# Mixers of a three-branch block: order of the convolution's norm, rows of the mixed high halves, and the order of the output product

## The diff under test

The convolution's norm is taken up earlier and split in smaller steps: in the first layer both regions' `lnA` and `lnB` stand between gate units 0, 1, 2 and 3; the reciprocal is done in pieces of 128 columns (`lnR`) and scaling and SiLU (`lnS`) are steps of their own woven beside the gate's products. Rows 6 and 7 of the high halves lie in a tile of their own, `MXC`. The half products take rows 6, 7, 4, 5 in this order and are emptied by VectorE and ScalarE in turn. In the first layer, the context columns (group 0) of the first two units of `w_out`'s second part run ahead of the rest of the recurrence's steps. The stages of the output heads are woven more closely (0.85 for 1.02) and some stand earlier in the last round; the gates' preparation has six steps in place of five. In all products the order of the three matmuls is high by high, high by low, low by high.

```diff
+    def first_group(self, job, banks, stages):
+        tasks = self.ahead([job])
+        groups = job[8]["groups"]
+        for x in tasks[0:2]:
+            self.task({**x, "more": {**x["more"], "groups": groups[0:1]}}, banks)
+        self.rest(stages)
+        self.filled()
+        for x in tasks[0:2]:
+            self.task({**x, "more": {**x["more"], "groups": groups[1:]}}, banks)
+        self.rest_of(tasks, banks)
+
+    def rest_of(self, tasks, banks):
+        for x in tasks[2:]:
+            x["slab"], x["unit"] = self.slab(x["name"], x["l"], x["k0"], x["nk"], x["c0"], x["w"]), len(self.units)
+            self.unit(x)
+        for x in tasks[2:]:
+            self.task(x, banks)
+        self.flush()
...
+            if st == 5 and x == ("mA", 1):
+                out += [("mO", l, c) for c in late]
+                late = []
...
-    prep = o.begin([("mPrep", l, i) for i in range(5)], 5.0, -6.0)
+    prep = o.begin([("mPrep", l, i) for i in range(6)], 4.5, -6.0)
...
-    stages = o.begin(stages, [us * 1.22 / before] * before + [us * 1.02 / (len(stages) - before)] * (len(stages) - before))
-    for i, (t0, tn, _) in enumerate(oregs):
-        o.products([F(1536 + 256 * i, 128, "og", "evacA", go, j0=2 * i)])
-        o.run(o.piece("lnA", [], [o.bank()], ["evacV"], l=l, t0=t0, tn=tn, how="lnA"), [ALL8], 1.7)
-        o.products([F(1664 + 256 * i, 128, "og", "evacA", go, j0=2 * i + 1)])
-        o.run(o.piece("lnB", [], [o.bank()], ["evacA"], l=l, t0=t0, tn=tn, how="lnB"), [ALL8], 1.7)
-    if l:
-        o.products([F(1792, 256, "og", "evacA", go, j0=2)])
-    for j in range(4, 8):
+    stages = o.begin(stages, [us * 1.22 / before] * before + [us * 0.85 / (len(stages) - before)] * (len(stages) - before))
+    def ln(kind, by, t0, tn):
+        o.run(o.piece(kind, [], [o.bank()], [by], l=l, t0=t0, tn=tn, how=kind), [ALL8], 1.7)
+
+    def root(t0, tn):
+        return [("lnR", l, t0, a) for a in range(t0, t0 + tn, 128)] + [("lnS", l, t0, tn)]
+
+    def og(j):
+        o.products([F(1536 + 128 * j, 128, "og", "evacA", go, j0=j)])
+
+    og(0)
+    t0, tn, _ = oregs[0]
+    ln("lnA", "evacV", t0, tn)
+    og(1)
+    ln("lnB", "evacA", t0, tn)
+    roots = o.begin(root(t0, tn), 1.4)
+    if l == 0:
+        t0, tn, _ = oregs[1]
+        o.end(roots)
+        ln("lnA", "evacV", t0, tn)
+        og(2)
+        ln("lnB", "evacA", t0, tn)
+        roots = o.begin(root(t0, tn), 1.4)
+    else:
+        og(2)
+    og(3)
+    o.end(roots)
+    for j in (6, 7, 4, 5):
         o.step("mxSplit", l, j)
     tag = f"o{l}a"
-    o.products([("H", "w_out", l, 4, 0, D, "half", "evacV", {"groups": go, "x": "MX", "tag": tag, "k0": 4})])
-    o.rest(stages)
-    o.filled()
-    o.step("gains", l, (1, 2) if l == 0 else (1, 2, 3))
-    o.turn = 3
-    o.products([("H", "w_out", l, 0, 0, D, "out", "evacV", {"groups": go, "x": "MX", "tag": tag, "k0": 0})], (0, 1, 2, 3))
+    o.products([("H", "w_out", l, 4, 0, D, "half", None, {"groups": go, "x": "MX", "tag": tag, "k0": 4, "ks": (2, 3, 0, 1)})])
+    late = ("H", "w_out", l, 0, 0, D, "out", "evacV", {"groups": go, "x": "MX", "tag": tag, "k0": 0})
+    if l == 0:
+        o.step("gains", l, (1, 2))
+        o.first_group(late, (0, 1, 2, 3), stages)
+    else:
+        o.rest(stages)
+        o.step("gains", l, (1, 2, 3))
+        o.turn = 3
+        o.products([late], (0, 1, 2, 3))
...
+    MXC = at_ar("MXC", 31776, [128, 2, NT])
...
+    def mixed_hi(k):
+        return MXC[:, k - 6, :] if k > 5 else MXH[:, k, :]
...
                 e.matmul(out, hi[:, k, :], xh, start=k == order[0], stop=False)
-                e.matmul(out, lo[:, k, :], xh, start=False, stop=False)
-                i = e.matmul(out, hi[:, k, :], xl, start=False, stop=k == order[7])
+                e.matmul(out, hi[:, k, :], xl, start=False, stop=False)
+                i = e.matmul(out, lo[:, k, :], xh, start=False, stop=k == order[7])
...
-        def lnB(p, n):
-            l, t0, tn = p["l"], p["t0"], p["tn"]
+        def lnR(l, t0, a):
+            rs = LNRS[:, a - t0:a - t0 + 128]
+            e.wait_ge(*at("evacA", ("ln root", l, t0)))
+            e.reciprocal(rs, rs).then_inc(*up("evacV"))
+
+        def lnS(l, t0, tn):
             rs = LNRS[:, 0:tn]
-            e.wait_ge(*at("evacA", n))
-            e.reciprocal(rs, rs).then_inc(*up("evacV"))
             e.wait_ge(*now("evacV"))
...
+        def half(p, n):
+            if p["free"][p["banks"][0]] == "evacA":
+                e.wait_ge(*at("matmuls", n))
+                e.activation(cols(p, OUT[:, p["jj"], :]), bank(p), ACT.Copy).then_inc(*up("evacA", n, ("half", p["l"], p["jj"], p["g0"])))
```

More of the change, by code:

```diff
@@ L158, in __init__ @@
         self.sums, self.loaded = [], []
+        self.halves = {}
         self.credit, self.period = 0.0, 7.0
@@ L525, in task @@
                 elif kind == "H":
-                    self.run(p, [(0, 1), (2, 3)], gn / 512 * 2.8)
+                    ks = more.get("ks", (0, 1, 2, 3))
+                    self.run(p, [ks[0:2], ks[2:4]], gn / 512 * 2.8)
                 else:
@@ L529, in task @@
                 self.last[how, l, who, more.get("dst")] = p
+                if how == "half":
+                    self.halves[l, x["jj"] + j // 128, g0] = who
                 if how in ("out", "out2", "roped", "few", "vheads") or how == "plus" and more["c"] == 3 or how == "gateY" and more["br"] == 2:
@@ L1055, in operands @@
             if p["x"] == "MX":
-                return MXH[:, k, :], MXL[:, k, :]
+                return mixed_hi(k), MXL[:, k, :]
             if p["x"] == "HR":
@@ L1144, in N @@
                 e.matmul(out, hi[:, k, :], xh, start=k == 0, stop=False)
-                e.matmul(out, lo[:, k, :], xh, start=False, stop=False)
-                i = e.matmul(out, hi[:, k, :], xl, start=False, stop=k == 3)
+                e.matmul(out, hi[:, k, :], xl, start=False, stop=False)
+                i = e.matmul(out, lo[:, k, :], xh, start=False, stop=k == 3)
                 if k == 3:
@@ L1155, in H @@
             out = PB[p["banks"][0]][:, 0:gn]
+            order = p.get("ks", (0, 1, 2, 3))
             for k in part:
@@ L1159, in H @@
                 xh, xl = [x[:, g0:g0 + gn] for x in operands(p, p["k0"] + k)]
[L1160 to L1163, removed]
+                e.matmul(out, hi[:, k, :], xh, start=k == order[0], stop=False)
+                e.matmul(out, hi[:, k, :], xl, start=False, stop=False)
+                i = e.matmul(out, lo[:, k, :], xh, start=False, stop=k == order[3])
+                if k == order[3]:
                     i.then_inc(*up("matmuls", p["n"]))
-                elif k == 1 and p["n"] == o.units[p["unit"]]["last"]:
+                elif k == order[1] and p["n"] == o.units[p["unit"]]["last"]:
                     i.then_inc(*up("halvesP", p["unit"]))
@@ L1322, in mPrep @@
                 e.matmul(B2[:, 0:64], ones[0:64, :], DG[0:64, :], start=True, stop=True).then_inc(*up("gatesP", (l, "GM")))
-            elif i == 4:
+            elif i == 5:
                 e.wait_ge(*at("gatesV", (l, "MR")))
@@ L1842, in half @@
         def half(p, n):
-            e.wait_ge(*at("matmuls", n))
-            e.tensor_copy(cols(p, OUT[:, p["jj"], :]), bank(p)).then_inc(*up("evacV", n, ("half", p["l"], p["jj"], p["g0"])))
+            if p["free"][p["banks"][0]] == "evacV":
+                e.wait_ge(*at("matmuls", n))
+                e.tensor_copy(cols(p, OUT[:, p["jj"], :]), bank(p)).then_inc(*up("evacV", n, ("half", p["l"], p["jj"], p["g0"])))
         def out(p, n):
@@ L1848, in out @@
             e.wait_ge(*at("matmuls", n))
-            e.wait_ge(*at("evacV", ("half", p["l"], p["jj"], p["g0"])))
+            who = o.halves[p["l"], p["jj"], p["g0"]]
+            e.wait_ge(*at(who, ("half", p["l"], p["jj"], p["g0"])))
             e.tensor_tensor(d, d, bank(p), ADD).then_inc(*up("evacV", n))
@@ L1906, in gateY @@
                 e.tensor_tensor(y, y, SGT[j], ADD).then_inc(*up("evacV", ("sum", l, n2, j)))
-        evacs = {"cu": cu, "glu": glu, "qk": qk, "v": v, "u": u, "ab": ab, "four": four, "lnA": lnA, "lnB": lnB, "half": half, "out": out,
+        evacs = {"cu": cu, "glu": glu, "qk": qk, "v": v, "u": u, "ab": ab, "four": four, "lnA": lnA, "half": half, "out": out,
                  "out2": out2, "relu2": relu2, "plus": plus, "v2": v2, "cp": cp, "silu2": silu2, "gateY": gateY}
@@ L1951, in mPrep @@
                     *up("gatesV", (l, "MR")))
+            elif i == 4:
                 e.wait_ge(*at("gatesA", (l, "DE")))
@@ L2283, in vector @@
         stages = {"start": start, "ev": ev, "post": post, "column": column, "offsets": offsets, "xsum": xsum, "gains": gains, "gains2": gains2, "rstd": rstd, "residual": residual,
-                  "modSplit": modSplit, "pads": pads, "conv": conv, "mPrep": mPrep, "mA": mA, "mB": mB, "mC": mC, "mD": mD, "mN": mN, "mO": mO,
```

(14 more changed lines are left out.)

## The program it belongs to

```python
def conv_module(z, w_dw, b_dw, g_ln, b_ln):
    a, gt = z[..., :CONV_WIDTH], z[..., CONV_WIDTH:]
    u = a * jax.nn.sigmoid(gt)
    u = dwconv(u, w_dw) + b_dw
    return jax.nn.silu(layernorm(u, g_ln, b_ln))

def token_mixers(hx, hc, w_in, w_out, ..., need_ctx):
    zx = hx @ w_in                       # 1024 x 2832
    zc = hc @ (w_in if need_ctx else w_in[:, :MLSTM_COLS])
    ym_x, ym_c = mlstm_mixer(zx, zc, w_qk_conv, b_gate, g_mlstm_norm, need_ctx)

    def merge(z, ym):                    # ym 512 wide, yf 256, yv 256
        yf = fourier_mix(z[..., F_OFF:C_OFF])
        yv = conv_module(z[..., C_OFF:P_IN], w_dw, b_dw, g_conv_ln, b_conv_ln)
        return jnp.concatenate([ym, yf, yv], axis=-1) @ w_out
...
```

## Baseline

| | before |
|---|---|
| median of three runs | 3199.28 us |
| the profiled execution, its time | 3193.02 us |
| its span | 3191.2 us |
| PE busy | 2956.1 us (93%) |
| DVE busy | 1575.1 us (49%) |
| ACT busy | 1062.5 us (33%) |
| POOL busy | 1195.7 us (37%) |
| chain that ended last | PE 79%, DVE 12%, ACT 4%, issue 3%, POOL 1% |

### Profiler output for the unedited kernel

One profiled execution on the slowest core, in us unless ns is written; L12 is line 12 of the kernel. 1 busy time (PEld: TensorE's weight loads), 2 busy tenths in 40 slices (PEclk: granted clock), 3 DMA queues, 4 the chain that ended last, 5 costly groups with the idle time before them and its releaser, 6 DMA issues.

```text
span 3191.2 us, 41548 instructions
## 1 busy us (share of the span) xinstructions
PE 2956.1 (93%) x15908; PEld 2395.5 (75%) x15908; DVE 1575.1 (49%) x2851; ACT 1062.5 (33%) x1956; POOL 1195.7 (37%) x862
## 2 busy tenths in 40 slices
PE   7999879999999979979999989999999999998898
PEld 4687768888888858767888867776678777776786
DVE  4683445555654357454743136724662347344822
ACT  3224434322213331443333333233433323334232
POOL 1131213334443422223565533242446433332555
PEclk9999878999999889988999989999999899999999
DMA  5232001334342112112564322121212222221121
GB/s 211 93 126 93 21 20 54 119 119 131 121 128 90 55 60 73 47 40 97 188 190 143 96 71 80 54 73 60 67 54 92 70 78 66 67 67 60 54 80 66
DMA packets 78388, 276.98 MB, mean 87 GB/s; under 512 B 8544, under 2 KB 10848, under 8 KB 77936
## 3 DMA queue, kind: packets, MB, share of 16 engines
q1 hardware_dynamic: 75824, 268.91, 26.2%
q10 hardware_dynamic: 2368, 5.42, 0.5%
HBM read 272.19 MB, written 2.10 MB: 86 GB/s over the span
## 4 chain that ended last, share of the span: by engine, by line
PE 79%; DVE 12%; ACT 4%; issue 3%; POOL 1%; DMA 0%; SPq 0%; DVEq 0%; ACTq 0%; POOLq 0%
PE pb L1105 18%; PE pb L1107 18%; PE pb L1106 17%; PE pb L1232 2%; PE pb L1127 2%; PE pb L1128 2%; PE pb L1129 2%; PE pb L1144 1%; DVE AR L1823 1%; PE pb L1145 1%; PE pb L1146 1%; PE pb L1190 1%; PE pb L1160 1%; PE pb L1240 1%; PE pb L1162 1%
## 5 line engine op out<-in xcount | busy, mean ns | idle before, releaser
L2750 POOL TENSOR_TENSOR RGR<-RG,WHI 128x512 fp32r<-128x512 f32 x708 | 1010.4, 1436 | 1744.0 <-ACT WHI L2322 1743.1
L2322 ACT ACTIVATE WHI<-RG 128x512 fp32r<-128x512 f32 x708 | 435.8, 623 | 676.2 <-PE pb L1107 503.2
L1105 PE MATMUL pb<-HI,WHI 128*128 128x512 f32 (+1 forms) x880 | 373.9, 425 | 10.4 <-DVE LO L1751 4.9
L1107 PE MATMUL pb<-LO,WHI 128*128 128x512 f32 (+1 forms) x880 | 351.5, 399 | 0.0
L1106 PE MATMUL pb<-HI,RGR 128*128 128x512 f32 (+1 forms) x880 | 350.5, 398 | 0.0
L1105 PE MATMUL pb<-HR,WHI 128*128 128x512 f32 (+1 forms) x768 | 276.9, 361 | 8.2 <-DVE HR L1751 5.6
L1107 PE MATMUL pb<-HR,WHI 128*128 128x512 f32 (+1 forms) x768 | 276.9, 360 | 0.0
L1106 PE MATMUL pb<-HR,RGR 128*128 128x512 f32 (+1 forms) x768 | 276.6, 360 | 0.0
L1107 PE MATMUL pb<-HIDR,WHI 128*128 128x512 f32 (+1 forms) x768 | 274.7, 358 | 0.0
L1106 PE MATMUL pb<-HIDR,RGR 128*128 128x512 f32 (+1 forms) x768 | 274.2, 357 | 0.0
L1105 PE MATMUL pb<-HIDR,WHI 128*128 128x512 f32 (+1 forms) x768 | 273.3, 356 | 0.0
(11 more groups left out here) (418 smaller groups left out, 5625.0 us busy)
## 6 DMA issues: line engine op xcount, KB each, us to landing
RG<-in_W_dram SPq DMA_DIRECT2D x504, 512.0 KB, 3.6
XCX<-in_xT_dram ACTq DMA_DIRECT2D x4, 512.0 KB, 11.8
out_dram<-XCX SPq DMA_DIRECT2D x8, 256.0 KB, 2.1
CS<-in_CST_dram ACTq DMA_DIRECT2D x1, 1027.0 KB, 4.8
XCC<-in_ctxT_dram SPq DMA_DIRECT2D x4, 256.0 KB, 13.5
AR<-in_VEC_dram ACTq DMA_DIRECT2D x1, 1024.0 KB, 5.2
CS<-in_CST_dram SPq DMA_DIRECT2D x1, 523.0 KB, 4.1
RG<-in_W_dram SPq DMA_DIRECT2D x2, 256.0 KB, 2.6
```

Source lines behind the costliest of these rows:

```text
L1105: e.matmul(out, hi[:, k, :], xh, start=k == order[0], stop=False)
L1107: i = e.matmul(out, hi[:, k, :], xl, start=False, stop=k == order[7])
L2322: e.activation(WHI[:, u % 2, h * n:h * n + n], RG[:, s % RING, h * n:h * n + n], ACT.Copy).then_inc(*up("weightsA", (u, h)))
L2750: e.tensor_tensor(RGR[:, s % RING, sl], RG[:, s % RING, sl], WHI[:, u % 2, sl].bitcast(F32), SUB).then_inc(*up("weightsG", (u, h)))
```

## Timing with the edit

About level: a run takes 0.19% less time than it did.

The changed kernel takes 3189.00 us (median of 19 runs, 3184.49 to 3192.39) against 3194.64 us before (19 runs): a ratio of 0.9981, 95% interval 0.9975 to 0.9988. The sign is as forecast, the size is not: 28 us were predicted, 5.6 us came, and 3189 lies within the stated range only towards its slow end. The forecast was counted from 3199.28 us, a median of three runs that the 19 runs put 4.6 us lower. The profiled execution of the changed kernel took 3192.08 us, at the slow end of its runs, so its span is to be read stretch by stretch and not as a whole.

The account below looks back on a forecast made before the run. TensorE was taken to bound the kernel, standing still for other engines late in both mixers. Gains of 12, 8 and 5 us (25) plus 6 for the clock, less 3, gave 28 us: 3171 us, range 3150 to 3192.

Parts of the forecast that it names:

- The norm: Ahead of the half products in both layers: earlier norm and separate rows for its high halves end waits, 12 us gained.
- The half products emptied by two engines: At the half products' banks in both layers: two engines emptying them shorten waits of 8.8 and 4.2 us, 8 us gained.
- The context columns first: Before the rest of the recurrence: short matmuls run while VectorE catches up, cutting an 8.8 us wait, 5 us gained.
- The clock: TensorE in the mixers of both layers: fewer waits keep its granted clock up, 6 us gained.
- The order of the three matmuls: In all products: the new order moves no work and is given nothing.
- What was set against the gain: Cost of more and smaller steps on VectorE and new waits on ScalarE, 3 us.
- the way that the prediction named as leading to a slower kernel: Both mixer stretches: VectorE's recurrence chain sets their end, waits return elsewhere, about 3205 us; slower by over 0.2%, chance 0.05.

## Review

### Why the prediction was right in its sign and wrong in its size and its reasons

The forecast was 28 us of gain (3199 to 3171 us, range 3150 to 3192); the change gave 5.6 us (3194.64 to 3189.00, ratio 0.9981, 0.9975 to 0.9988). The chance of 0.87 went to a gain of over 0.2%, and 0.08 to what came, 0.19%.

**The main cause.** The change moved TensorE's waits instead of ending them: TensorE idles 232.8 us after it and 235.1 us before, where waits of 25 us were to go. Of the parts that the prediction aimed at, undone one at a time in the changed kernel, none cost time that can be told from zero: with the norm back in its old place it took 3187.71 us, with the half products emptied by VectorE alone 3189.72 us, without the context columns ahead 3186.49 us. In the two mixers only one stretch idles clearly less, from the first half product to the first MLP product of the first layer (31.1 to 26.8 us), and that comes from the closer weaving of the recurrence's last stages. The prediction gave this part no gain and named it only as something that might push the norm back. The old kernel with the closer weaving alone took 3188.11 us (0.9978, 0.9970 to 0.9987) with 27.3 us of idle in that stretch: as much as the whole change gained. Without the context columns and with the old weaving, all other parts in place, the idle there was 30.1 us. So the sign came right, as far as the runs show, by a part that the prediction had not priced, and that is luck.

The cause of the 5.6 us is not shown as closely as that of the idle time. The kernel with the old weaving and without the context columns took 3188.41 us (0.9984, 0.9975 to 0.9993), which is no slower. In its profiled execution that stretch was as long as before the change (181.9 and 180.9 us), and what was shorter was the part behind it, up to the first half product of the second layer: 835.9 us at a granted clock of 0.97, against 844.7 us at 0.95, with 39.0 and 40.1 us of idle. The closer weaving is thus enough for a gain of this size, but it isn't shown to be needed.

**The norm (12 us predicted, nothing found): the step that failed most.** The prediction took the wait of 8.4 us ahead of the first half product (the first step of `w_out`, on the rows of the convolution and the Fourier branch), and one of 4.8 us in the second layer, as ended because the convolution's norm is taken up earlier. It never asked at what time the norm would end in VectorE's and ScalarE's queues. The reciprocal's first piece began 9.4 us earlier, but the pieces were woven between stages of the recurrence for which VectorE waits, and the last ended at 354.2 us, where the old one ended at 354.8. And the splitting of the norm's rows still stood behind the last gate unit: eviction, weight halves on ScalarE, weight halves on GpSimd, then the rows. The wait was 8.9 us. With the norm back in its old place the kernel took 3187.71 us (0.9982, 0.9973 to 0.9991) and waited 9.0 us, so the early norm was worth nothing that can be told from zero. With the norm in one go and its rows split ahead of the last gate unit the kernel took 3177.90 us (0.9945, 0.9931 to 0.9959) and the two waits for the split rows, 9.8 us together, became two of 3.3 us together, while TensorE's idle time in all fell from 232.8 to 218.0 us: the mechanism that the prediction priced at 12 us is there and worth 11 us, but only with the steps in that order. Whether the norm in one go or the earlier splitting does more of it is open, as no run has one without the other. The norm's rows of their own allow that order, by the layout of the tiles and not by a run without them; in the changed kernel they bring nothing, since the copies into them stand behind the last gate unit all the same and begin at 359.62 us. The 4.8 us in the second layer was misread besides: the line that ended it makes the low halves of the heads, not of the norm's rows. The wait for the norm's rows there was 3.3 us before and 4.5 us after.

**The half products emptied by two engines (8 us predicted).** The prediction took most of the waits at the banks that the half products fill, 8.8 us in the first layer and 4.2 in the second, as ended because ScalarE empties every other bank. They did vanish, from 8.8 us to none in the first layer, but not through this. With VectorE alone emptying them they stayed away in the first layer (3189.72 us, 0.9989, 0.9980 to 0.9998); with two engines and the old weaving of the recurrence's last stages 5.03 and 3.73 us were back. A bank that VectorE empties is still freed in VectorE's order; what counts here is which of the recurrence's steps stand ahead of it there.

**The context columns first (5 us predicted).** The prediction took 5 us off the wait of 8.8 us for the last heads, because short matmuls of `w_out` on the context's columns run meanwhile. Without them the kernel took 3186.49 us (0.9976, 0.9965 to 0.9987), with the same idle in the first layer's last part (26.7 against 26.8 us) and no wait of 8.8 us. Placed ahead of this queue of steps that wait for each other, these matmuls take no wait away.

**The clock (6 us predicted for fewer waits), seen in one stretch, given back in others, and not shown to come from the waits.** In the stretch where the idle fell by 4.3 us the granted clock rose from 0.81 to 0.86 and the busy time fell by 7.1 us, the size expected. But with the old order of the three matmuls of a product, all else as changed, that stretch had the same idle (26.5 us) and ran at 0.83, busy for 149.4 us, nearly as long as before (149.8). And outside the four mixer stretches TensorE was busy 8.0 us longer in the profiled execution (2957.5 - 338.9 against 2956.1 - 345.5), for the same matmuls: the clock fell at other moments. One place early in the first layer shows it, sixteen equal matmuls behind equal waits of 0.68 us. Before, they ran at a granted clock of 1.00, which is 2.4 GHz throughout, and after at 0.60, most of them at 1.2 GHz:

```profile
124.27 3.69 PE L1190 MATMUL pb<-RG,AR 128*128 128x256 f32 x16 [0.68 <-ACT AR L2443]
```

```profile
125.04 6.06 PE L1245 MATMUL pb<-RG,AR 128*128 128x256 f32 x16 [0.68 <-ACT AR L2503]
```

The Trainium skill, "TensorE: Matmul & The Clock Gate", section "What's actually happening", says that the engine is slowed by default and released by activity, and that the number of matmuls that run slow varies between runs of one kernel. These rows agree in that the level in force differs for unchanged work, though they come from two kernels and not from two runs of one.

**The order of the three matmuls (0 us predicted)** is left open within some 7 us. With the old order, all else as changed, the kernel took 3182.20 us (0.9968, 0.9955 to 0.9980), below the 3189.00 of the change. Its interval overlaps that of the change only just, and its profiled execution was the slowest of its five runs. In the traces no cost is seen: the mean of a 128x512 matmul of the first layer's MLP on the hidden rows is 394 to 397 ns in either order, and the long part in which nothing but the order differs took 1703.7 to 1706.6 us in the three traces with the old order, and 1704.5 to 1709.4 us in those with the new one. If the new order costs what the medians say, the rest of the change gained more than 5.6 us, and more than the closer weaving alone.

**What was set against the gain (3 us)** for smaller steps on VectorE and new waits on ScalarE is not separated by any run. Of the way that the prediction named as leading to a slower kernel, one half came: waits returned elsewhere. But the closer weaving, which was to push the norm back, shortened the first layer's last part.

### What to carry to other kernels

Before a wait is booked as saved, follow the operation that ends it through the queues of all engines it crosses, and name the time at which it will end in its new place; starting earlier is worth nothing if each piece stands behind steps that wait. When several parts aim at one dependent chain, try the schedule of the chain alone first: here it gave as much as the whole change. And compare idle time stretch by stretch as well as the total: here the 19 runs of the changed kernel lie 7.9 us apart (3184.49 to 3192.39), more than the 5.6 us that the change gained, and the part from the first layer's first MLP product to the second layer's first half product took 835.4 to 845.5 us in the nine traces, with 36.2 to 41.2 us of idle.

### What the runs showed of the hardware

Equal idle time did not make equal length. The changed kernel and the one with the old order of matmuls have the same idle in the last part of the first layer's mixer (26.8 and 26.5 us), and that part took 169.5 us at a granted clock of 0.86 in one and 175.9 us at 0.83 in the other. The part behind it gave that back: 843.1 us at 0.96 in the first and 836.6 us at 0.96 in the second, so that the two parts together took 1012.6 and 1012.5 us. Without the context columns ahead it was the same, 176.4 and 835.4 us. So the length of one stretch is no measure of what an edit is worth; its idle time was steadier, 26.5 to 27.0 us in the five kernels that share the closer weaving and the late splitting of the rows.

A table load (ScalarE's switch to another set of functions) took 1.28 us in every group of rows of the kernels before and after, and the next activation began 0.01 us behind it (356.80 + 1.28 = 358.08, start 358.09). The Trainium skill, "ScalarE: Activation LUTs", section "What ACT_TABLE_LOAD costs", states 1283 ns for the load, with which this agrees, and some 1380 ns more for a drain, of which these rows show nothing between neighbours in the queue. Here the measurement decides: one switch added 1.28 us to the chain behind the norm.
